# Gate matmuls of a gated recurrence as pairs of 64-row matmuls, with the order of tanhs and key transposes changed

### What is the reference?

```python
def rg_lru(x, gate_r_w, gate_r_b, gate_i_w, gate_i_b, lam):
    xb = xf.reshape(bsz, s, RG_BLOCKS, RG_BLOCK_DIM)          # 8 blocks of 64
    r = sigmoid(einsum("bsgi,gij->bsgj", xb, gate_r_w).reshape(bsz, s, D_RG) + gate_r_b)
    i = sigmoid(einsum("bsgi,gij->bsgj", xb, gate_i_w).reshape(bsz, s, D_RG) + gate_i_b)
    log_a = -RG_C * r * softplus(-lam)
    a = exp(log_a)
    b_in = sqrt(-expm1(2.0 * log_a)) * (i * xf)
    ...                                                       # h = scan of h*a + b_in

def mlstm_chunkwise(q, k, v, log_i, log_f):
    kw = jnp.exp(w - m_loc[..., None])                        # key weights
    c_loc = jnp.einsum("bhcl,bhcld,bhcle->bhcde", kw, k, v)   # state terms
    ...

x = x + rmsnorm(concat(y_rg, y_ml) @ W_out)
x = x + rmsnorm(relu(rmsnorm(x) @ W_up)**2 @ W_down)
```

### Which lines change?

The weights of both gates lie in one 128x128 tile per group: rows are a block's inputs, columns hold the r gate of one block and the i gate of the other. A matmul takes 64 rows and all 128 columns; the two matmuls of a pair use the two halves of the rows and write to two PSUM banks. The i gates so come out in the other half of the partitions, and each tanh becomes two of 64 partitions. The gates are made for two groups at a time, the tanhs of both groups run ahead of the decays of the first, and both key transposes of a tile stand one projection job later.

```diff
-                def recurrence_gates(t, g):
-                    n = t * NG + g
-                    if n >= 2:
-                        pe.wait_ge(sem("ri_taken"), n - 1)
...
-                    pe.wait_ge(sem("xc_split"), n + 1)
-                    xh, xl = xc_hi[:, g // 2, g % 2, :], xc_lo[:, g // 2, g % 2, :]
-                    for z in range(2):
-                        hi, lo = gate_hi[:, z, g, :], gate_lo[:, z, g, :]
-                        ins = three(ri_ps[g % 2][:, z * TS:(z + 1) * TS], ((hi, xh), (hi, xl), (lo, xh)), True, True)
-                    ins.then_inc(sem("ri_mm"), 1)
+                def recurrence_gates(t, p):
+                    n = t * NG + 2 * p
+                    if n:
+                        pe.wait_ge(sem("ri_taken"), n)
...
+                    pe.wait_ge(sem("xc_split"), n + 2)
+                    for j in range(2):
+                        for z, (w, x) in enumerate(((gate_hi, xc_hi), (gate_hi, xc_lo), (gate_lo, xc_hi))):
+                            for block in range(2):
+                                rows = blocks_of_64[block]
+                                ins = nc.tensor.matmul(ri_ps[block][:, j * TS:(j + 1) * TS], w[rows, 2 * p + j, :], x[rows, p, j, :],
+                                                       start=(z == 0), stop=(z == 2))
+                    ins.then_inc(sem("ri_mm"), 2)
...
                 for t in range(1, NT):
                     job(t, 0)
+                    keys_to_tokens(t - 1, 1)
                     state_terms(t - 1, 0)
                     gates_to_tokens(t)
                     job(t, 1)
                     job(t, 2)
                     decay_sums(t)
                     state_terms(t - 1, 1)
                     recurrence_gates(t, 0)
-                    recurrence_gates(t, 1)
                     job(t, 3)
...
-                    recurrence_gates(t, 2)
-                    recurrence_gates(t, 3)
+                    recurrence_gates(t, 1)
                     job(t, 4)
...
                         spread_stabiliser(t)
+                        job(t, 5)
                         keys_to_tokens(t, 0)
-                        job(t, 5)
                     if not own:
                         spread_rstd(t + 1)
                         gate_sums(t + 1)
-                        keys_to_tokens(t, 1)
...
-                def recurrence(t, g):
+                def gate_tanhs(t, g):
+                    n = t * NG + g
+                    p, j = g // 2, g % 2
+                    act.wait_ge(sem("ri_mm"), n + 1)
+                    if t:
+                        act.wait_ge(sem("h_made"), n - 3)
+                    even, odd = blocks_of_64
+                    cols = slice(j * TS, (j + 1) * TS)
+                    nc.scalar.activation(tr[even, p, j, :], ri_ps[0][even, cols], ACT.Tanh, scale=0.5, bias=half_rb[even, g:g + 1])
+                    nc.scalar.activation(tr[odd, p, j, :], ri_ps[1][odd, cols], ACT.Tanh, scale=0.5, bias=half_rb[odd, g:g + 1]
+                                         ).then_inc(sem("tr_made"), 1)
+                    nc.scalar.activation(ti[even, p, j, :], ri_ps[0][odd, cols], ACT.Tanh, scale=0.5, bias=half_ib[odd, g:g + 1])
+                    nc.scalar.activation(ti[odd, p, j, :], ri_ps[1][even, cols], ACT.Tanh, scale=0.5, bias=half_ib[even, g:g + 1]
+                                         ).then_inc(sem("ri_taken"), 1)
+
+                def decays(t, g):
...
                     first_tap(t, 2)
-                    recurrence(t, 0)
+                    gate_tanhs(t, 0)
+                    gate_tanhs(t, 1)
+                    decays(t, 0)
...
-                    recurrence(t, 1)
+                    decays(t, 1)
...
                     tanh_of_k(t, 0)
-                    recurrence(t, 2)
+                    gate_tanhs(t, 2)
+                    gate_tanhs(t, 3)
+                    decays(t, 2)
...
-                    recurrence(t, 3)
+                    decays(t, 3)
                     tanh_of_k(t, 1)
```

More of the change, by code:

```diff
@@ L119, in build @@
         region("rstd_bc", 2 * XW * 4)
-        region("gate_hi", 2 * NG * P * 4)
-        region("gate_lo", 2 * NG * P * 4)
+        region("gate_hi", NG * P * 4)
+        region("gate_lo", NG * P * 4)
         region("consts", 5 * P * 4)
@@ L155, in build @@
         rstd_bc = at("rstd_bc", "rstd_bc", [P, 2, XW])
-        gate_hi = at("gate_hi", "gate_hi", [P, 2, NG, P], F32R)
-        gate_lo = at("gate_lo", "gate_lo", [P, 2, NG, P], F32R)
-        gate_raw = at("gate_raw", "ktok", [P, 2, NG, P])
+        gate_hi = at("gate_hi", "gate_hi", [P, NG, P], F32R)
+        gate_lo = at("gate_lo", "gate_lo", [P, NG, P], F32R)
+        gate_raw = at("gate_raw", "ktok", [P, NG, P])
         wif_g = at("wif_g", "tk", [P, KT, 8])
@@ L209, in build @@
         halves = [slice(i * HALF, (i + 1) * HALF) for i in range(2)]
+        blocks_of_64 = (slice(0, P // 2), slice(P // 2, P))
         qbuf = at("qbuf", "X0", [P, NG, XW])
@@ L779, in _ @@
                 recurrence_gates(0, 0)
+                largest_to_rows(0)
                 recurrence_gates(0, 1)
-                largest_to_rows(0)
-                recurrence_gates(0, 2)
-                recurrence_gates(0, 3)
                 first_tokens(4)
@@ L788, in _ @@
                 gate_sums(1)
-                keys_to_tokens(0, 1)
                 for t in range(1, NT):
@@ L969, in recurrence @@
                         act.wait_ge(sem("rate_made"), 1)
[L970 to L976, removed]
                     act.wait_ge(sem("tr_made"), n + 1)
@@ L2005 @@
                           columns(rg_conv_b), columns(np.asarray(ml_conv_b)[:, :512]), columns(np.asarray(ml_conv_b)[:, 512:]),
-                          columns(rg_gate_r_b), columns(rg_gate_i_b), columns(rg_lambda), columns(rg_out_gain),
+                          columns(rg_gate_r_b), np.roll(columns(rg_gate_i_b), P // 2, axis=0), columns(rg_lambda), columns(rg_out_gain),
                           columns(ml_out_gain)], axis=1)
-    gate_w = np.zeros((P, 2, NG, P), f)
+    gate_w = np.zeros((P, NG, P), f)
     for z, m in enumerate((rg_gate_r_w, rg_gate_i_w)):
         for b in range(8):
-            half = 64 * (b % 2)
-            gate_w[half:half + 64, z, b // 2, half:half + 64] = np.asarray(m)[0, b]
+            rows, cols = 64 * (b % 2), 64 * ((b + z) % 2)
+            gate_w[rows:rows + 64, b // 2, cols:cols + 64] = np.asarray(m)[0, b]
     consts, sel = constants()
```

### What did one profiled run look like?

The page is one execution under the profiler, slowest core; times in us unless marked ns, Lnnn a source line. Parts: engine busy times, 40 slices in busy tenths (PEclk is TensorE's granted clock), DMA queues, the critical chain, the costliest instruction groups (busy, mean ns, idle before and its releaser), DMA issues.

```text
span 636.7 us, 10650 instructions; the slowest of 8 cores (635.0 to 636.7 us)
## 1 busy us (share of the span) xinstructions
PE 605.6 (95%) x3903; PEld 541.0 (85%) x3903; DVE 473.7 (74%) x1067; ACT 353.3 (55%) x656; POOL 20.9 (3%) x42
## 2 busy tenths in 40 slices
PE   3697999999999999999999999999899999999996
PEld 3696898998998999989989979887788888888884
DVE  3679888687697795876986989889975666655564
ACT  4577558357365383572572777575465444554442
POOL 0250000000000000000000000000000000000000
PEclk9977999999999999999999999999999999999999
DMA  8970121021110110110006122387576556656621
GB/s 217 320 223 29 68 67 68 1 68 68 61 54 20 67 69 1 67 68 2 1 28 206 67 68 66 99 220 243 140 226 198 174 190 177 189 196 194 198 72 66
DMA packets 18635, 72.54 MB, mean 114 GB/s; under 512 B 2580, under 2 KB 2580, under 8 KB 16536
## 3 DMA queue, kind: packets, MB, share of 16 engines
q1 hardware_dynamic: 18584, 71.87, 36.8%
HBM read 70.81 MB, written 1.05 MB: 113 GB/s over the span
## 4 chain that ended last, share of the span: by engine, by line
PE 83%; DVE 10%; ACT 2%; issue 2%; DMA 2%; SPq 1%; DVEq 0%
PE ps L454 60%; PE ps L751 8%; PE ps L752 4%; PE ps L512 2%; PE ps L629 2%; PE ps L562 2%; DMA first_raw<-w_in 2%; PE ps L615 1%; DVE wo_lo L1321 1%; DVE qc L1560 1%; DVE wg_lo L1321 1%; DVE wk_lo L1321 1%; PE ps L549 0%; DVE wout_lo L1318 0%; DVE h_t L1505 0%
## 5 line engine op out<-in xcount | busy, mean ns | idle before, releaser
L751 PE MATMUL ps<-v_hl,up_hi 128*128 128x512 f32 x240 | 85.7, 397 | 0.0
L1179 ACT ACTIVATE up_hi<-late_raw 128x1024 fp32r<-128x1024 f32 x32 | 34.0, 1061 | 71.9 <-PE ps L454 69.3
L752 PE MATMUL ps<-v_hl,up_lo 128*128 128x256 f32 x240 | 67.3, 280 | 0.0
L454 PE MATMUL ps<-x_hi,wx_hi 128*128 128x256 f32 x224 | 64.1, 286 | 0.0
L454 PE MATMUL ps<-x_lo,wx_hi 128*128 128x256 f32 x224 | 62.9, 281 | 0.0
L454 PE MATMUL ps<-x_lo,wk_hi 128*128 128x256 f32 x224 | 62.9, 281 | 0.0
L454 PE MATMUL ps<-x_hi,wk_hi 128*128 128x256 f32 x224 | 62.8, 280 | 0.0
L454 PE MATMUL ps<-x_hi,wx_lo 128*128 128x256 f32 x224 | 62.7, 280 | 0.0
L454 PE MATMUL ps<-x_hi,wk_lo 128*128 128x256 f32 x224 | 62.6, 280 | 0.0
L929 ACT ACTIVATE xc<-xbuf,par 128x256 f32<-128x256 f32 x32 | 17.5, 594 | 71.3 <-DVE xbuf L1354 71.3
L1740 DVE TENSOR_TENSOR ff_lo<-ff_sq,ff_hi 128x256 fp32r<-128x256 f32 x32 | 13.6, 425 | 56.3 <-ACT ff_hi L1201 56.1
(11 more groups left out here) (323 smaller groups left out, 1694.0 us busy)
## 6 DMA issues: line engine op xcount, KB each, us to landing
late_raw<-w_up SPq DMA_DIRECT2D x32, 512.0 KB, 3.9
late_raw<-w_down SPq DMA_DIRECT2D x32, 512.0 KB, 4.8
x_tok<-xt SPq DMA_DIRECT2D x8, 1024.0 KB, 6.8
x_raw<-xw SPq DMA_DIRECT2D x7, 1040.0 KB, 6.4
first_raw<-w_in SPq DMA_DIRECT2D x12, 512.0 KB, 9.5
late_raw<-w_in SPq DMA_DIRECT2D x9, 512.0 KB, 4.0
late_raw<-w_out SPq DMA_DIRECT2D x8, 512.0 KB, 4.8
g_raw<-w_in SPq DMA_DIRECT2D x3, 512.0 KB, 12.1
```

The costliest lines, as they stand in the source:

```text
L454: ins = nc.tensor.matmul(out_, w, x, start=(start and z == 0), stop=(stop and z == len(pairs) - 1))
L751: nc.tensor.matmul(bank, up_hi[f % RING][:, c, :], v_hl[:, c, :], start=(c == 0), stop=False)
L752: ins = nc.tensor.matmul(bank[:, 0:TS], up_lo[f % RING][:, c, :], v_hl[:, c, 0:TS], start=False, stop=(c == KT - 1))
L1179: nc.scalar.activation(up_hi[f % RING][:], raw_slot(i)[:].rearrange("p (k n) -> p k n", n=P), ACT.Copy).then_inc(sem("up_high"), 1)
```

### How long did it take before?

| | |
|---|---|
| time, median of 3 runs | 639.06 us (638.73 to 639.2) |
| profiled execution | 638.68 us, span 636.7 us on the slowest core |
| cores | 635.0 to 636.7 us |
| PE (matmuls) busy | 605.6 us, 95% |
| DVE (VectorE) busy | 473.7 us, 74% |
| ACT (ScalarE) busy | 353.3 us, 55% |
| chain that ended last | PE 83%, DVE 10%, ACT 2% |

### What did the forecast say?

TensorE was taken to bound the steps over the tiles. Six steps at -1.2 + 0.8 us, -1.2 us in the own step and about +0.5 us in the first gave -3 us, rounded to -2.5 us: 636.5 us, range 632 to 640 us.

### Faster or slower?

The edit cost 1.1% of the run time.

The changed kernel takes 646.6 us (median; 645.26 to 646.67 in undisturbed runs) against 639.13 us: the ratio is 1.011, with a 95% interval of 1.009 to 1.013. It is slower by about 1.1%, outside the predicted range of 632 to 640 us. One run at 684.31 us had a whole die at a lower granted clock and is left out of the ratio.

A forecast was written before the change was run, and what follows sets the result against it.

The forecast's parts named there:

- The pairs overlap: Gate matmuls on TensorE: two 64-row matmuls run at once, saving 0.6 us per group, 1.2 us per step, in eight steps.
- The stall before the state terms: Steps 1 to 6: chain from the later key transposes, 9.6 us against TensorE's 8.8 us, stalls TensorE 0.8 us each.
- the steps' forecast of -2.4 us: Six steps between the tiles: -1.2 us from the gates and +0.8 us from the stall in each, -2.4 us together.
- The doubled tanhs: Gate tanhs on ScalarE: delay it by some 1.5 us per group, which its idle time, 45% of the span, should take.
- +0.5 us up to tile 1: First step: about 0.5 us longer, through later square roots on ScalarE.
- -1.2 us for the own tile: Own tile's step: 1.2 us shorter through the gate matmuls.
- 0.5 us, by rounding: Tail of the kernel: the sum of -3 us rounded to -2.5 us.
- The predicted way to slower: Every step: pairs don't overlap, switches add 0.3 us and the stall 0.8 us, about 646 us; chance of slower 0.15.

### Why was the prediction wrong?

**The outcome and its main cause.** 636.5 us were forecast, with a range of 632 to 640 us; 646.6 us were measured, 1.1% slower than before. The main cause is that each gate tanh became two of 64 partitions: undoing this alone is worth 1.2% in the changed kernel. With the halved tanhs alone put into the kernel before, it took 648.09 us against 638.57 us. With tanhs over all 128 partitions put back into the changed kernel (half the channels then get the other gate's value), it took 638.19 us. The moved key transposes cost a smaller amount: with them at their old places the changed kernel took 642.35 us. With both undone it took 631.98 us, so what is left of the change (the pairs, gate weights of half the size, the tanhs ahead of the decays) is a gain of 1.1%.

**The pairs overlap: right, but half of the gain goes to the switches.** A step (the way from one tile's gate transposes to the next tile's; six lie between tile 1 and the own tile) has two gate stages, each the gates of two groups of 128 channels. The prediction took 0.6 us off each, after 0.15 us for entering and leaving the split array. The stage did shrink by 0.59 us (1.49 to 0.90). But the state terms ahead of the first stage took 0.18 us longer until the gates began (1.09 us against 0.91 us), and the first whole-array matmul after it was followed after 0.23 us, not 0.12 us. That is 0.29 us per stage, and 0.3 us of gain is left. So this term of the sum was twice too large: with whole tanhs and the transposes at their old places the six steps fell from 259.41 to 255.71 us, 0.62 us a step where 1.2 us were forecast. The Trainium skill (TensorEngine Tiling (Array Packing), Key Properties) says that a change of tiling mode drains TensorE; these two gaps agree with it. Not all of that kernel's gain is the overlap: of the 6.7 us between the two spans (636.7 and 630.0 us) 2.35 us are an earlier start of tile 1, and its first gate matmul already starts at 45.32 us in place of 47.86 us. GpSimd makes the low parts of the halved gate weights ahead of it in 1.61 us in place of 2.73 us; that this is the reason is not shown.

**The stall before the state terms: right.** Later transposes were to start a chain (copy of the keys, decay exponentials, key weights, two value evictions with the scans between them) of 9.6 us, against 8.8 us of work for TensorE. The trace shows 9.63 us and a wait of 0.63 us, which ends 0.10 us after the last value eviction, as the prediction had it. With whole tanhs, moving the transposes took the six steps from 255.71 to 261.56 us, 0.98 us a step: the idle time, and the matmuls that restart more slowly behind it. Together with the smaller gain of the gates this turns the steps' forecast of -2.4 us into +2.05 us.

**The doubled tanhs: the step that failed.** The prediction said that they delay ScalarE by some 1.5 us per gate stage and that its idle time, 45% of the span, takes that. The delay was 2.45 us, as the half tanhs also follow each other more slowly (0.49 us against 0.36 us). And the idle share was an average over the whole span. In the first and the own tile there is next to no idle time behind the tanhs: there ScalarE prepares the inputs or the weights of what follows, in its queue behind them. In the first tile of the kernel before, it worked from 57.57 to 68.51 us without a wait, in the own tile from the first key tap at 353.22 to 378.53 with one wait of 0.65 us. So the high parts of the g and o weights (the own tile's projections come in the order q, g, o) were made later, the low parts behind them too, and TensorE waited 0.80 us for g and 2.02 us for o. From the first q to the first o matmul it took 29.18 us where it took 25.84 us. In the steps of the changed kernel the half tanhs cost nothing (261.46 us, and 261.56 us with whole ones), because there the later transposes already set the length of a step. With the transposes at their old places the idle time did not take them there either: half tanhs made the six steps 2.07 us longer in the kernel before (259.41 to 261.48) and 2.55 us longer beside the pairs (255.71 to 258.26).

**A cost that the prediction did not see: the granted clock behind the new waits.** On the slowest core TensorE stood 3.33 us in the first tile, until the diagonal for the next square roots was made behind the late tanhs (1.87 us on the slowest core with whole tanhs), and 2.02 us for the o weights. Windows of that core after either wait (us, PE busy, PEclk, DMA share, GB/s):

```profile
64.00:68.00 4.00, 2.06 (x11) 1.00 0.56 191
68.00:72.00 4.00, 2.60 (x12) 0.56 0.18 75
72.00:76.00 4.00, 4.00 (x23) 0.59 0.02 4
...
404.00:408.00 4.00, 2.35 (x15) 1.00 0.32 110
408.00:412.00 4.00, 3.63 (x11) 0.72 0.84 271
412.00:416.00 4.00, 4.00 (x16) 0.85 0.04 16
```

The granted clock falls to near half (1.2 in place of 2.4 GHz) after the first wait, and for part of the time after the second. The kernel before has one such stretch in its first tile (0.58 and 0.56 from 52 to 60 us, behind a wait of 3.13 us for the gate tanhs); the changed kernel has one there (0.92 and 0.65 from 48 to 56 us) and these two besides. From the first o matmul to the last matmul this core took 230.45 us; before, and on six of the changed kernel's eight cores, it is 228.8 to 228.9 us. In the first tile too this core stands alone: tile 1 starts at 81.58 us on it, at 78.35 to 79.57 us on the other seven, and at 78.33 to 80.07 us before. The metric is the slowest core, so both count in full: the median core's span grew from 636.4 to 640.7 us, the slowest core's from 636.7 to 644.7 us.

**The sum.** On the slowest cores of the two profiled runs: tile 1 starts 1.51 us later, the steps take 2.05 us more, the own tile up to q 0.47 us less, q to g 1.38 us and g to o 1.96 us more, and the rest 1.57 us more: 8.0 us, as the spans (636.7 and 644.7 us). The forecast had +0.5 us up to tile 1 without a row behind it, -2.4 us for the steps, -1.2 us for the own tile, and 0.5 us, by rounding, for all behind it. The predicted way to slower, pairs that don't overlap, named 646 us: that is the right time by luck, as the trace excludes its mechanism.

What was not tried: the order of tanhs ahead of decays and the smaller gate weights, each by itself. Both are in the fastest kernel of all, so neither is a large cost; how much either gains is not shown.

### What carries over to other kernels?

When a layout makes a matmul cheaper, price what reads its result: here 0.3 us saved on TensorE per gate stage stands against 2.45 us more on ScalarE for the same stage. Idle time of an engine counts only in the part of the kernel where the added work falls: look there at what stands behind it in that engine's queue, and who waits for that. And where a metric is the slowest of eight cores, a wait of 2 to 3 us on TensorE can cost more than its length, when the granted clock falls behind it: here 1.57 us more on top of the 2.02 us wait.

### What did the runs show of the hardware that was not expected?

- **Half tanhs don't overlap.** Tanhs of 128 partitions are 0.46 us long and start every 0.36 us; tanhs of 64 partitions are 0.47 us long and start every 0.49 us, in the changed kernel and in the kernel before with half tanhs alike. The Trainium skill (ScalarE: Activation LUTs, What ACT_TABLE_LOAD costs) states that ACTIVATEs back to back overlap by about 93 ns: the rows of 128 partitions agree (0.10 us), those of 64 do not. What takes the overlap away is open.
- **The same wait lowers the clock on some cores only.** In the run of the changed kernel one core waited 2.00 us for the o weights (until 405.21 us) and kept its clock; the slowest waited 2.02 us (until 408.37 us) and lost it. Of the eight cores, whose waits were 1.91 to 2.02 us, two lost it. Why these two is open. The core that kept it, in the same windows as above:

```profile
404.00:408.00 4.00, 2.79 (x12) 1.00 0.80 243
408.00:412.00 4.00, 4.00 (x20) 1.00 0.20 77
412.00:416.00 4.00, 4.00 (x19) 1.00 0.01 2
```
